# Prompt attention of a hybrid decoder step: two PSUM banks of transposes copied by one ScalarE instruction

## The edit

ScalarE's copies now read banks 4 and 5 in one instruction: the weights of both heads of a chunk, and both halves of the key rows or value rows. Each copy waits for the transposes of the second bank. On TensorE the transposes keep their order; those of either bank wait for the copy that takes both banks of the item before. The count of `taken` is now one per chunk. Row copies count two on their semaphore.

```diff
+        taken_by = lambda n: (sum(x[0] == "turn" for x in items[:n]) + 1) // 2
...
-                def take(item):
-                    n = number[item]
-                    act.wait_ge(S["turned"], n + 1)
-                    if item[0] == "rows":
-                        _, j, which, half = item
...
-                        ins = act.activation(rows[:, j % 2, 4 * half:4 * half + 4],
-                                             ps[4 + n % 2].rearrange("p (b n) -> p b n", b=4), ACT.Copy)
-                        ins.then_inc(S["v_rows" if which else "k_rows"], 1)
-                    else:
-                        _, s, h, c = item
-                        n0, n1 = chunks(s)[c]
-                        if s >= 2:
-                            act.wait_ge(S["pv"], s - 1)
-                        act.activation(wT[:, s % 2, h, n0:n1], ps[4 + n % 2][:, 0:n1 - n0], ACT.Copy).then_inc(S["taken"], 1)
+                both = self.psum[:, 4 * HALF:6 * HALF]
+
+                def take_rows(j, which):
+                    act.wait_ge(S["turned"], number["rows", j, which, 1] + 1)
...
+                    act.activation((ktm, vtm)[which][:, j % 2], both.rearrange("p (b n) -> p b n", b=8),
+                                   ACT.Copy).then_inc(S["v_rows" if which else "k_rows"], 2)
+
+                def take_chunk(s, c):
+                    n0, n1 = chunks(s)[c]
+                    act.wait_ge(S["turned"], number["turn", s, 1, c] + 1)
+                    if s >= 2:
+                        act.wait_ge(S["pv"], s - 1)
+                    act.activation(wT[:, s % 2, :, n0:n1], both.rearrange("p (h n) -> p h n", h=2)[:, :, 0:n1 - n0],
+                                   ACT.Copy).then_inc(S["taken"], 1)
...
                     if n >= 2:
                         before = items[n - 2]
                         if before[0] == "rows":
-                            pe.wait_ge(S["v_rows" if before[2] else "k_rows"], before[1] * 2 + before[3] + 1)
+                            pe.wait_ge(S["v_rows" if before[2] else "k_rows"], before[1] * 2 + 2)
                         else:
-                            pe.wait_ge(S["taken"], sum(x[0] == "turn" for x in items[:n - 1]))
+                            pe.wait_ge(S["taken"], taken_by(n - 1))
...
-                    pe.wait_ge(S["taken"], sum(x[0] == "turn" for x in items[:number[of_step(s)[-1]] + 1]))
+                    pe.wait_ge(S["taken"], taken_by(number[of_step(s)[-1]] + 1))
```

More of the change, by code:

```diff
@@ L2582, in odds @@
                                        bias=bias[:, 2 * j + h:2 * j + h + 1], scale=0.125).then_inc(S["chance"], 1)
-                def take(item):
-                    n = number[item]
-                    act.wait_ge(S["turned"], n + 1)
-                    if item[0] == "rows":
-                        _, j, which, half = item
[L2589 to L2593, removed]
-                        ins = act.activation(rows[:, j % 2, 4 * half:4 * half + 4],
-                                             ps[4 + n % 2].rearrange("p (b n) -> p b n", b=4), ACT.Copy)
-                        ins.then_inc(S["v_rows" if which else "k_rows"], 1)
-                    else:
-                        _, s, h, c = item
-                        n0, n1 = chunks(s)[c]
-                        if s >= 2:
-                            act.wait_ge(S["pv"], s - 1)
-                        act.activation(wT[:, s % 2, h, n0:n1], ps[4 + n % 2][:, 0:n1 - n0], ACT.Copy).then_inc(S["taken"], 1)
+                both = self.psum[:, 4 * HALF:6 * HALF]
+                def take_rows(j, which):
+                    act.wait_ge(S["turned"], number["rows", j, which, 1] + 1)
+                    if j >= 2:
+                        act.wait_ge(stores[j % 2], j // 2 * 32)
+                        if which:
+                            act.wait_ge(S["pv"], (j - 1) * BLOCKS)
+                    act.activation((ktm, vtm)[which][:, j % 2], both.rearrange("p (b n) -> p b n", b=8),
[7 more added lines that the diff above has]
+                                   ACT.Copy).then_inc(S["taken"], 1)
                 def out(s):
@@ L2610, in _ @@
                     if i < STEPS and i % BLOCKS == 0:
-                        for item in of_rows(i // BLOCKS):
-                            take(item)
+                        for which in range(2):
+                            take_rows(i // BLOCKS, which)
                     for c in range(2):
@@ L2616, in _ @@
                         if 2 <= i < STEPS + 2 and c < len(chunks(i - 2)):
-                            for item in of_chunk(i - 2, c):
-                                take(item)
+                            take_chunk(i - 2, c)
                     if i >= 4 and (i - 4) % 4 == 3:
```

## The computation

```python
def sb_weights(z, q_pos, k_pos):
    mask = k_pos[None, :] < q_pos[:, None]
    log_keep = jnp.where(mask, jax.nn.log_sigmoid(-z), 0.0)
    after = lax.cumsum(log_keep, axis=z.ndim - 1, reverse=True) - log_keep
    return jnp.where(mask, jnp.exp(jax.nn.log_sigmoid(z) + after), 0.0)

def block(args):                       # one block of 128 queries
    q_blk, q_p = args
    z = jnp.einsum('bqhd,bkhd->bhqk', q_blk, k).astype(F32) * scale + bias_f
    w = sb_weights(z, q_p, k_pos)
    return jnp.einsum('bhqk,bkhd->bqhd', w.astype(v.dtype), v)
```

## Where the time went without the edit

| what | value |
|---|---|
| median of three runs | 2843.67 us |
| profiled execution, its own time | 2848.97 us |
| its span in the profile | 2847.3 us |
| granted TensorE clock, mean of the span | 0.963 |
| the stage (first and last weight copies) | 1296.9 to 1446.2 us |
| busy in 1370 to 1410 us: TensorE, VectorE, ScalarE | 34.96, 31.32, 35.92 us |
| granted clock in 1370 to 1410 us | 1.00 |
| line 2602 (weight copies), in 1295 to 1450 us | 96 copies, 43.2 us busy |
| line 2594 (row copies), whole span | 16 copies, median 597 ns |

### Profiler output for the unedited kernel

How to read it: one execution, slowest core, us unless ns; L and a number is a source line. 1 busy time by engine, 2 the same in 40 slices (tenths; PEclk the granted TensorE clock), 3 DMA queues, 4 the chain that set the end, 5 groups by cost and what they waited for, 6 DMA issues and landing times. The chain is left out here.

```text
span 2847.3 us, 46030 instructions
## 1 busy us (share of the span) xinstructions
PE 2616.9 (92%) x15819; PEld 2117.8 (74%) x15819; DVE 2042.4 (72%) x2814; ACT 848.9 (30%) x1538; POOL 374.4 (13%) x588
## 2 busy tenths in 40 slices
PE   6779899999999999998859889998989999999998
PEld 4457666666666667875534689884979999999998
DVE  6549999988998956777773273538367677777767
ACT  4231112111122124018941451413233222222225
POOL 1010032322223220220042000033000000000000
PEclk8789999999999999999989989999989999999999
DMA  9876699989899863544167641126101112111121
GB/s 354 299 259 201 177 326 327 333 301 324 298 332 341 314 203 130 151 123 96 32 192 252 237 134 52 45 82 229 53 23 46 59 44 59 44 44 44 44 59 75
DMA packets 346757, 479.78 MB, mean 169 GB/s; under 512 B 35400, under 2 KB 228293, under 8 KB 344750
## 3 DMA queue, kind: packets, MB, share of 16 engines
q1 hardware_dynamic: 303718, 334.87, 35.9%
q0 software_dynamic: 42448, 142.33, 14.4%
q10 hardware_dynamic: 408, 0.31, 0.0%
HBM read 452.96 MB, written 22.36 MB: 167 GB/s over the span
## 5 line engine op out<-in xcount | busy, mean ns | idle before, releaser
L111 PE MATMUL banks<-ffn_ghi,whi 128*128 128x344 f32 (+1 forms) x880 | 318.0, 361 | 18.8 <-DVE xT L2249 10.4
L84 ACT ACTIVATE whi<-raw 128x1024 fp32r<-128x1024 f32 (+1 forms) x118 | 121.4, 1041 | 675.1 <-PE banks L113 582.8
L113 PE MATMUL banks<-ffn_ghi,wlo 128*128 128x344 f32 (+1 forms) x880 | 310.1, 352 | 0.0
L112 PE MATMUL banks<-ffn_glo,whi 128*128 128x344 f32 (+1 forms) x880 | 308.8, 351 | 0.0
L111 PE MATMUL banks<-a_hhi,whi 128*128 128x512 f32 x704 | 287.9, 409 | 6.9 <-DVE wlo L88 6.1
L611 POOL DMA_DIRECT2D ffn_vt<-in_cache_v_dram x384 | 206.1, 537 | 656.0 <-issue 651.0
L624 DVE TENSOR_TENSOR ffn_kt<-ffn_kt,ffn_q 128x1024 f32<-128x1024 f32 x224 | 272.4, 1216 | 24.2 <-DMA ffn_kt<-in_cache_k_dram 24.0
L113 PE MATMUL banks<-a_hhi,wlo 128*128 128x512 f32 x704 | 278.4, 395 | 0.0
L112 PE MATMUL banks<-a_hlo,whi 128*128 128x512 f32 x704 | 278.2, 395 | 0.0
L629 DVE TENSOR_REDUCE ffn_z<-ffn_kt 128x16 f32<-128x1024 f32 x224 | 272.5, 1217 | 5.7
L111 PEld LDWEIGHTS banks<-ffn_ghi,whi 128*128 128x128 f32 x880 | 166.4, 189 | 67.4 <-issue 23.5
(11 more groups left out here) (506 smaller groups left out, 5938.0 us busy)
## 6 DMA issues: line engine op xcount, KB each, us to landing
ffn_kt<-in_cache_k_dram SPq DMA_DIRECT2D x448, 256.0 KB, 4.4
ffn_vt<-in_cache_v_dram POOLq DMA_DIRECT2D x384, 256.0 KB, 5.0
raw<-in_w_ffn_gate_dram SPq DMA_DIRECT2D x44, 512.0 KB, 5.1
raw<-in_w_ffn_up_dram SPq DMA_DIRECT2D x44, 512.0 KB, 5.1
raw<-in_w_ffn_down_dram SPq DMA_DIRECT2D x44, 512.0 KB, 4.6
last_kt<-in_cache_k_dram POOLq DMA_DIRECT2D x64, 256.0 KB, 3.1
s_vt<-in_cache_v_dram POOLq DMA_DIRECT2D x64, 256.0 KB, 5.5
s_vt<-in_cache_v_dram SPq DMA_DIRECT2D x64, 256.0 KB, 7.3
```

The lines of the kernel that those rows point to most:

```text
L84: act.activation(self.k.whi[c % W_RING][:, 0:self.width], self.slots[s][:, 0:self.width], ACT.Copy).then_inc(self.hi_done, 1)
L111: pe.matmul(out, whi, rhi, start=first, stop=False)
L112: pe.matmul(out, whi, rlo, start=False, stop=False)
L113: return pe.matmul(out, wlo, rhi, start=False, stop=last)
```

## On the chip

Run time went up by 0.78%.

| what | before | after |
|---|---|---|
| median of 15 runs each | 2842.68 us | 2868.4 us |
| ratio, 95% interval | 1 | 1.0078 [1.0064, 1.0092] |
| profiled execution, its own time | 2848.97 us | 2867.06 us |
| its span | 2847.3 us | 2865.4 us |
| stage: start of the first 128-key scan to start of the last value product | 156.3 us | 174.9 us |

The change makes the kernel slower. The ratio with its interval is estimated from all the executions; the two medians alone stand at 1.0090. The two spans differ by 18.1 us, and the stage accounts for all of it: the next stage's first product starts at 1451.24 us before and at 1469.31 us after.

A forecast was written before the change was run, and what follows sets the result against it. It took ScalarE as close to full in the middle of the stage (35.9 of 40 us busy). Losses of 11 and 3 us less a 3.4 us gain made about +10 us: 2853 us (+0.34%), range 2842 to 2862.

The forecast's parts named there:

- within 0.5%: Whole kernel: time within 0.5% of before, chance 0.69, against 0.05 for faster and 0.26 for slower.
- The gain: ScalarE's copies: a merged pair saves about 0.06 us; 8 row pairs and 48 weight pairs give 3.4 us at most.
- the first rows: First key and value row copies of the stage: lost alternation of the two banks costs 1.4 us.
- the three changes of head pair: Rows and two long steps' chunks without sigmoids between: transposes and copies take turns, 2.6 us lost at each change.
- the last two steps: End of the stage: lost alternation of the two banks costs 1.8 us.
- copies that wait longer in the long steps: Copies that already waited for transposes wait about 0.4 us longer, some two per head pair: 3 us.
- The strongest other side: Queues absorb most exposed waits, as TensorE waits for sigmoids in long steps; only the 3.4 us remain: 2840 us.

## Looking back

### Why the prediction was wrong

The forecast was 2853 us, a range of 2842 to 2862, and "within 0.5%" as the likeliest outcome. The measured median is 2868.4 us, and the ratio 1.0078. The direction was right, the size was not.

**The main cause.** Two banks that had alternated were tied together. With one copy for both banks, TensorE can't transpose into one bank while ScalarE empties the other, so wherever chunks follow each other without sigmoids between them the two engines take turns. A kernel with only the new waits, which still made two copies of one bank each, took 2872.19 us (four executions, ratio 1.0085, 1.0055 to 1.0115): the waits carry the whole loss, the two-bank instruction none of it. The waits cost time in two ways. The engines stand idle in turns, which is about 11.6 of the 18.6 us that the traced stage lost, and at these idle times TensorE's clock fell to half, which is about the other 7.0.

**The gain was sized right.** I put it at 3.4 us, 0.06 us for each of 56 pairs. ScalarE's busy time fell by 3.4 us, from 848.9 to 845.5. The Trainium skill, page "Perfetto Trace Analysis", section "Optimizing Scalar/DVE Operations", gives about 51 ns for ScalarE's access overhead per instruction on PSUM; the 0.06 us per pair agree. The same section also says: "If Scalar/Vector aren't saturated, but are causing bubbles on other engines, breaking up instructions may allow work to be completed sooner." At the head-pair change this is what the traces show in reverse: ScalarE was not quite full there before (4.75 and 4.70 us busy in two stretches of 5), and TensorE's bubbles grew from 0.25 to 1.16 us when the copies were joined and waited for both banks.

**The places of the loss were right, and at full clock their size nearly so.** The forecast put 11 us on the first rows, the three changes of head pair and the last two steps, and 3 us on copies that wait longer in the long steps; with the gain taken off, 10.6 us. With TensorE kept busy by one added matmul behind the key transposes and one behind the value transposes, a stretch at full clock from one head pair's first scan to the next took 42.38 us, against 39.16 before: +3.2, net of the gain. Merging the rows alone gave +1.6 of it and merging the weights alone +1.65. The long steps lose 0.37 us each in three steps of a head pair, where I had two of 0.4. Adding +1.2 for the first head pair (35.1 us in the kernel with two added matmuls, less 0.4 for its longer fill, against 33.5 before), twice 3.2, and +4.0 for the last with its tail (48.5 us in the kernel with one added matmul, 44.5 before) gives 11.6 us at full clock.

**The step that failed is the sum.** It had no term for TensorE's clock: it counted idle time of TensorE only as idle time and priced all transposes at their duration at full clock (1.09 and 1.03 us). After the change TensorE stands idle 0.91 and then 1.16 us ahead of the value transposes, and its granted clock falls from 1.00 (2.4 GHz) to 0.50 (1.2 GHz) just there; eight transposes take 1.84 to 1.97 us, and the score products behind them stretch too. In the profiled execution the stage lost 18.6 us, and 11.6 of them at full clock; the other 7.0 are the three drops, 2.3 us each. The price of the lower clock could have been read before the change. At the start of the stage the clock is at 0.50 there as well (1284 to 1290 us), and TensorE's timeline of 1284 to 1296 us has the transposes of keys and values in it:

```profile
1287.13 3.43 PE L2671 MATMUL banks<-ident,qkvu 128*128 128x128 f32 x16
```

Sixteen transposes took 3.43 us there, most of it at 0.50, against 1.09 us for eight at full clock. What that trace does not show is a drop at a change of head pair. Where one or two added matmuls filled the idle times the medians were 2859.82 and 2861.19 us, against 2868.01 and 2868.4 without. Of these 20 executions with added matmuls 14 took less than 2863 us, of the 21 without 2.

**The strongest other side** was that the queues would absorb the waits and leave 2840 us. In most steps they do: outside the change of head pair a step differs by at most 0.4 us either way. At the changes of head pair they don't: the steps on either side of one lost 2.0 and 0.3 us at full clock.

**What stays open.** The ratio stands for 22 us (18 to 26), and the traced pair of executions shows 18.1. The traced execution before was itself 6.3 us above its kernel's median, with the clock at 1.00 in the stage behind the first scan, so the pair shows less than the medians do. What is beyond was not located. The mean granted clock of the changed kernel's 15 runs goes from 0.962 at 2857 us to 0.951 at 2876 and 0.954 at 2879 us, so drops at other places that fall differently from run to run are a likely part; that is argued and not shown. The intervals of the ratios with and without the added matmuls overlap, so the price of a drop rests on the traced stretches and not on the medians. In the later trace of the changed kernel one of the three drops was missing. Why the clock also fell at other places of the stage in the traces of both kernels with added matmuls, and whether the added work has a part in that, was not isolated: with one added matmul the traced stage took 171.9 us, where full clock throughout would have given 167.9.

### What to carry to other kernels

Count first whether a merged copy spans the two buffers that alternate: here it saved 0.06 us of ScalarE per pair and cost a net 3.2 us per head pair at full clock, because producer and consumer had to take turns wherever no other work lay between. Merge across buffers only where the consumer has work enough between two copies to cover the producer's refill (about 1.1 us here), and keep the pair apart elsewhere; such a mixed form was not run here. When a change adds idle time to TensorE in a tight place, price the work behind it at the lower clock too, and look for a stretch of the trace before that is already at the lower clock: here the first row transposes were.

### What the runs showed of the hardware

- One ScalarE copy of 1024 columns out of two PSUM banks took 1.02 us, and two of 512 columns back to back 1.08 to 1.09 us.
- The granted clock fell at the second of two idle times of TensorE, 0.9 to 1.0 and 1.16 to 1.18 us long with eight transposes between them, or in the transposes behind it: in seven of nine changes of head pair in three traces with all the new waits, and not in the other two. With the rows alone merged (0.84 and 1.17 us) it fell at two of three, once only during a third idle time of 1.17 us.
- Transposes of 128 by 128 float32 follow the clock: eight took 1.09 us at 1.00 and 1.97 us at 0.50, where they had to wait for both banks.
- Matmuls whose result nobody reads, put into the idle times, kept the clock at 1.00 there, at six changes out of six, but not in the rest of the stage. Two of 128 by 512 float32 took 1.88 us and reached past the idle time, one took 1.02 us and fitted.
